# Gate rows and modulation rows requested later in the expert stream of a two-layer diffusion step

## What was changed

Three transfers or groups of transfers on SyncE's queue move; none is added or left out. The third expert's down weights wait until the first read-back of a tile has landed (`xs_landed2`). The gate rows and, in layer 0, the late modulation rows (two transfers of 64 KB, two of 32.1 KB) are asked for inside the loop, behind the requests of its fifth pass (e = 4: gate/up of expert 7 and down of expert 6).

```diff
+GATES_AT = 4
...
             load_dn(l, 0)
             load_gu(l, 2)
             load_dn(l, 1)
+            sp.wait_ge(S("xs_landed2", l), 16 * XQ)
             load_dn(l, 2)
-            if l == 0:
-                mod_fetch(1, 1)
-            sp.wait_ge(S("h_ready"), NTILE * (l + 1))
-            for v in range(2):
-                sp.dma_start(gate_m[:, v * D:(v + 1) * D], modrow[l][v, 5:6, :].broadcast_to([P, D])).then_inc(S("gates_m"), 16)
             sp.wait_ge(S("routed"), l + 1)
             for e in range(NE - RING_N):
                 end = end_of(e)
@@
                     end = end_of(e - 1)
                     sp.wait_ge(S("y_done", l), end)
                     load_dn(l, e + RING_N - 1)
+                if e == GATES_AT:
+                    sp.wait_ge(S("h_ready"), NTILE * (l + 1))
+                    for v in range(2):
+                        sp.dma_start(gate_m[:, v * D:(v + 1) * D], modrow[l][v, 5:6, :].broadcast_to([P, D])).then_inc(S("gates_m"), 16)
+                    if l == 0:
+                        mod_fetch(1, 1)
             end = end_of(NE - RING_N - 1)
             sp.wait_ge(S("y_done", l), end)
             load_dn(l, NE - 1)
```

## The program it belongs to

```python
mod_s = jax.nn.silu(c) @ ada_w[l] + ada_b[l]
sh_a_s, sc_a_s, gt_a_s, sh_m_s, sc_m_s, gt_m_s = jnp.split(mod_s, 6, axis=-1)
...
hs = modulate(rms_norm(xs, norm_ffn[l]), sh_m_s, sc_m_s)
xs = xs + gt_m_s[:, None, :] * hier_moe(hs, *moe_prm)

def hier_moe(h, ...):          # top-1 group of experts, then top-2 inside it
    ...
    hid = jax.nn.silu(jnp.einsum('nd,edf->nef', xt, w_gate)) * jnp.einsum('nd,edf->nef', xt, w_up)
    hid = hid * combine[:, :, None].astype(hid.dtype)
    out = jnp.einsum('nef,efd->nd', hid, w_down)
```

## Baseline

| | |
|---|---|
| time, median of 3 runs | 1282.0 us (1281.82 to 1284.33) |
| the profiled execution | 1282.83 us, span 1281.0 us |
| TensorE busy | 1212.7 us (95%) |
| VectorE, ScalarE, GpSimd busy | 590.9, 441.2, 58.0 us |
| DMA over the span | 289.68 MB, 226 GB/s on average |
| chain that ended last | TensorE 74%, DMA 7%, ScalarE 6%, VectorE 5%, SyncE's queue 3% |
| gate/up transfers, 128 of 512.0 KB | 12.7 us from issue to landing (median) |
| gate and normalisation rows, 12 of 512.0 KB | 13.2 us |
| late modulation rows on SyncE's queue | 4 of 64.0 KB and 4 of 32.1 KB, 11.0 and 11.2 us |

### Profiler output for the unedited kernel

The page is one execution under the profiler, slowest core; times in us unless marked ns, Lnnn a source line. Parts: engine busy times, 40 slices in busy tenths (PEclk is TensorE's granted clock), DMA queues, the critical chain, the costliest instruction groups (busy, mean ns, idle before and its releaser), DMA issues.

```text
span 1281.0 us, 16366 instructions
## 1 busy us (share of the span) xinstructions
PE 1212.7 (95%) x5099; PEld 653.0 (51%) x5100; DVE 590.9 (46%) x1348; ACT 441.2 (34%) x903; POOL 58.0 (5%) x63
## 2 busy tenths in 40 slices
PE   6999999999999999999969998899999999999997
PEld 4555555555554474443325444566654574444443
DVE  1332555555543664222328545887834653222216
ACT  2433656565641121110112326677722111111122
POOL 0103000000000120000021000000000210000002
PEclk9999999999999999999989999899999999999999
DMA  9979999632363177999975001500020369989947
GB/s 370 413 304 376 395 414 413 259 103 103 125 244 144 48 280 232 353 356 360 372 284 224 9 1 50 218 1 2 1 99 1 115 264 331 354 291 333 355 183 266
DMA packets 88641, 289.68 MB, mean 226 GB/s; under 512 B 9369, under 2 KB 27740, under 8 KB 87292
## 3 DMA queue, kind: packets, MB, share of 16 engines
q1 hardware_dynamic: 46176, 185.23, 39.6%
q0 software_dynamic: 16640, 64.59, 13.0%
q10 hardware_dynamic: 25756, 38.98, 9.0%
HBM read 214.03 MB, written 74.73 MB: 225 GB/s over the span
## 4 chain that ended last, share of the span: by engine, by line
PE 74%; DMA 7%; ACT 6%; DVE 5%; SPq 3%; issue 3%; ACTq 1%; DVEq 1%; POOL 0%; POOLq 0%
PE ps L2208 15%; PE ps L1785 11%; PE ps L1804 11%; PE ps L1727 7%; PE ps L2237 6%; PE ps L2088 4%; DMA arena<-in_moe_gu 4%; PE ps L1909 3%; PE ps L2287 3%; PE ps L2051 3%; PE ps L1838 2%; PE ps L2150 2%; ACT arena L746 2%; PE ps L2061 2%; PE ps L1747 2%
## 5 line engine op out<-in xcount | busy, mean ns | idle before, releaser
L2208 PE MATMUL ps<-arena 128*128 (+1 forms) x560 | 246.3, 593 | 0.0
L1727 PE MATMUL ps<-const,arena 128*128 128x128 f32 (+2 forms) x1000 | 145.0, 278 | 24.8 <-DMA const<-in_const 8.1
L2208 PEld LDWEIGHTS ps<-arena 128*128 128x128 f32 x560 | 103.8, 190 | 117.3 <-issue 117.2
L1727 PEld LDWEIGHTS ps<-const,arena 128*128 128x128 f32 (+2 forms) x1000 | 114.8, 142 | 84.9 <-issue 44.5
L1785 PE MATMUL ps<-arena 128*128 128x512 f32 (+2 forms) x400 | 152.1, 535 | 4.8 <-DVE arena L1306 1.4
L1187 DVE TENSOR_REDUCE hst<-ps 128x1 f32<-128x640 f32 (+1 forms) x160 | 111.0, 715 | 85.7 <-PE ps L2088 71.1
L1804 PE MATMUL ps<-arena 128*128 128x512 f32 x320 | 142.0, 597 | 1.4 <-issue 1.4
L2237 PE MATMUL ps<-arena 128*128 (+1 forms) x280 | 126.1, 593 | 2.2 <-ACT arena L890 2.2
L746 ACT ACTIVATE arena<-ps,hst 128x640 f32<-128x640 f32 (+1 forms) x160 | 112.6, 707 | 40.2 <-DVE hst L1187 39.9
L1785 PEld LDWEIGHTS ps<-arena 128*128 128x128 f32 x400 | 74.4, 190 | 74.3 <-issue 58.6
L1804 PEld LDWEIGHTS ps<-arena 128*128 128x128 f32 x320 | 59.1, 190 | 69.8 <-issue 69.7
(11 more groups left out here) (233 smaller groups left out, 1199.7 us busy)
## 6 DMA issues: line engine op xcount, KB each, us to landing
arena<-in_moe_gu SPq DMA_DIRECT2D x128, 512.0 KB, 12.7
arena<-in_ada_w SPq DMA_DIRECT2D x62, 768.0 KB, 11.9
slot_rows<-arena POOLq DMA_DIRECT2D x10, 4096.0 KB, 68.3
arena<-in_moe_w_down SPq DMA_DIRECT2D x64, 512.0 KB, 15.5
slot_rows<-arena ACTq DMA_DIRECT2D x33, 512.0 KB, 9.6
arena<-slot_rows ACTq DMA_DIRECT2D x124, 128.0 KB, 13.6
arena<-mod_rows SPq DMA_DIRECT2D x12, 512.0 KB, 13.2
arena<-in_gqa_w_qkv SPq DMA_DIRECT2D x12, 512.0 KB, 13.7
```

What stands on the lines that cost most here:

```text
L1727: return nc.tensor.transpose(out, in_, ident[0:rows, 0:rows])
L2208: last = mm(bank(gu_bank(u)), e_xsT[:, nth(u, D)][:, k * P:(k + 1) * P], w(k * BANK, BANK), start=k == 0, stop=k == KD - 1)
```

## A guess before measuring

The prediction took layer 0's expert passes to be bound by weight transfers on full DMA engines, from about 500 to 645 us. Sum: 1282.0 + 3.2 = 1285.2 us, range 1282.6 to 1287.6.

## On the chip

About level: a run takes 0.32% more time than it did.

The changed kernel takes 1288.37 us (median of 17 runs, 1286.55 to 1291.1). The kernel before, timed beside it, takes 1284.13 us (17 runs, 1281.62 to 1286.83), so its first three runs, 1282.0 us, lay 2.1 us low. The ratio is 1.0032, 95% interval [1.0024, 1.004]: slower by about 4.1 us. The profiled executions have spans of 1281.0 us before and 1285.4 us after.

A forecast was written before the change was run, and what follows sets the result against it.

The forecast's parts named there:

- Gate and modulation rows enter the saturated stretch: Layer 0's full DMA stream, ahead of weights for passes 8 to 15: 1.24 MB at 357 GB/s cost 3.5 us.
- the guess that a broadcast might move faster: Gate and modulation rows in layer 0's stream: a somewhat faster broadcast lets them cost 3.2 us instead of 3.5.
- Nothing up to the end of the layer takes it back: Layer 0 after the moved rows: later weights stay late to the layer's end, keeping the whole 3.2 us loss.
- The third down weights fit the lull: Layer 0, 480 to 500 us, DMA about half idle: 1 MiB needs some 3 us and lands before the stream starts.
- the read-back, even if sooner, shortens nothing: Layer 0, 490 to 501 us: starting 1.5 us sooner gains nothing; routing plan and ScalarE's issues set the chain.
- Layer 1 pays nothing: Layer 1: TensorE has no wait for weights, its longest group being 1.6 us for VectorE, so the move costs nothing.
- a base of 1282.0: Whole kernel before the change: the time of 1282.0 us to which the forecast added its cost.
- a price of 3.2 us: Layer 0's expert passes: the moved rows delay the weights behind them by 3.2 us, the only cost in the sum.

## Afterwards

### Why the prediction was right in direction and low in level

**The main cause.** The kernel became slower by 0.32%, about 4.1 us, because 1.24 MB of rows that nobody needs early (two gate rows, each broadcast to 512 KB, and 0.19 MB of modulation rows) left a lull of the DMA engines and entered the full weight stream of the first layer's experts, ahead of weights that TensorE waits for. With just these rows put back ahead of the stream, the other parts of the change kept, the time was 1.0002 of before [0.9991, 1.0012]. With the gate rows alone left in the fifth pass it was 1.0027, and with these put behind the layer's last down weights 1.0006. The price shows where it should: TensorE's waits for landed weights grew from 6.4 to 8.4 us, and one product behind such a wait ran 1.35 us longer at a lower clock, together 3.35 us.

**"Gate and modulation rows enter the saturated stretch: 1.24 MB at 357 GB/s are 3.5 us."** Right. From the seventh tile, where both traces stand level, to the layer's last down product the changed kernel took 3.48 us longer; that the two agree so closely is luck, since with both groups put back ahead of the stream the trace was still 0.4 us from before. The forecast then took 3.2 us, on the guess that a broadcast might move faster. No run shows that: the gate rows alone (1.05 MB, 2.9 us at that rate) cost 3.1 us there. But 0.3 us is less than single traces can tell.

**"Nothing up to the end of the layer takes it back", and the sum adds nothing behind it.** The first half held, the second perhaps not. Between the last down product and the next layer's first projection the profiled execution lost another 0.8 us (24.1 against 23.3 us). Before and after, the first gather of the experts' results there (chain of waits) was:

```profile
661.73 5.16 DMA arena<-slot_rows,slot_i
```

```profile
665.23 6.10 DMA arena<-slot_rows,slot_i
```

With both groups put back the stretch took 23.3 us, in the other three experiments 23.7 to 24.0. The gather is not the whole of it: with the gate rows alone in the fifth pass it took 5.14 us and the stretch still 23.8. Why the stretch grows was not settled.

**"The third down weights fit the lull, and the read-back, even if sooner, shortens nothing."** Borne out. The read-back was asked for at 484.60 instead of 485.76 us, and ScalarE's silu, which lets the third tile begin, came at 500.16 instead of 500.15: it waits for the routing plan and ScalarE's own issues. The third down weights, asked for at 489.19 us, moved between two stretches in which the DMA engines stood idle (share 0.00 from 489 to 490 and from 494 to 495 us), so they were down as the stream began (first request at 494.11). With only layer 0's rows put back this part stays, and the time, 1284.16 us, was 1.0002 of before.

**"Layer 1 pays nothing, since TensorE never waits for weights there."** Borne out: its waits still name no weights, and from its first projection to the store of its last tile but one 562.0 us became 561.9.

**The level: the step that failed.** The forecast of 1285.2 us was a base of 1282.0 and a price of 3.2 us; the time, 1288.37 us, lies 3.2 us above it and above the range, which ended at 1287.6. The step that failed is the base. The three runs that it rested on had a median of 1282.0, seventeen have 1284.13 (1281.62 to 1286.83), and that is 2.1 us of the 3.2. From 1284.13 the same sum gives 1287.3, and a range as wide would have reached to 1289.7. The price came out at about 4.1 us, 3.1 to 5.1 by the interval of the ratio, which still holds 3.2, so the times do not show that term wrong. Where it was low, the traces put it at 3.5 for the rows and 0.8 behind the layer's last product, the latter with its cause open.

**The tempting other reading.** After the change SyncE asked for the next gate/up weights at 544.37 instead of 539.95 us, 4.4 us late, which looks like the whole loss. It is not: with the same rows requested by GpSimd's queue those weights were asked for at 539.55 us, and the kernel still took 1.0026 of before. Asking late did move a wait: the tile of those weights waited 5.2 us, against 2.0 with GpSimd's queue. But the DMA engines stayed full (share 1.04 from 500 to 645 us, before and after), and the next two tiles did not wait at all.

### What to carry to other kernels

Moving a transfer is worth what the DMA engines do at its two ends: taken out of a lull and put ahead of weights in a full stretch, it cost about its bytes at the stream's rate here, from SyncE's queue and from GpSimd's. Put such rows ahead of a stretch in which the share of the engines falls below one (1.0002 here), or behind the last weights that TensorE waits for in the layer (1.0006). A read-back that was asked for 1.2 us sooner gained nothing, since the chain of waits did not run through it. And the spread of a base taken from three runs belongs in the range as well as the effect does.

### What was not expected

The extra wait was not spread evenly. In the changed kernel one tile, the ninth, took most of it at once, and then TensorE's clock fell (timeline, then windows, where the granted clock is the third number from the right):

```profile
569.59 0.69 PE L1730 MATMUL ps<-const,arena 128*128 128x128 f32 x2 [5.18 <-POOLq L673]
570.07 8.38 PE L2211 MATMUL ps<-arena 128*128 x16
```

```profile
569.00:571.00 2.00, 1.41 (x4) 0.90 (x5) 0.69 (x2) 0.00 (x0) 0.00 (x0) 0.59 1.06 344
571.00:573.00 2.00, 2.00 (x4) 0.86 (x3) 1.67 (x1) 0.00 (x0) 0.00 (x0) 0.56 1.04 341
573.00:576.00 3.00, 3.00 (x8) 1.33 (x7) 0.00 (x0) 0.00 (x0) 0.00 (x0) 1.00 1.02 411
```

TensorE had been idle for 5.2 us; the stretches of 0.59 and 0.56 lie near its lower level of 1.2 GHz (half of 2.4), and the tile's gate/up product took 8.38 us instead of 7.03. These 1.35 us did not come on top of the 3.5. The stream went on meanwhile, and the next two tiles found their weights there, so the slow product stands for waiting that would otherwise have come behind it. In the run with the gate rows alone in the fifth pass the longest such wait was 2.3 us and the clock stayed at 1.00 in that stretch. There the waits alone grew by 3.0 us, and the layer's last down product was still 3.1 us late: where the stream set the end, it mattered little at which tile TensorE waited.
